# Feed forward: one product of 512 columns for the high weights, a bank for each 128 features, and an addition in the bank

## The diff under test

For the feed forward's up and gate products, the high rows (slab slot 0) and the low rows (now slab slot 9) are read as one operand of 512 columns, so a product of the high weights with both fills a whole bank: the left half holds high by high, the right half high by low. The low weights' products with the high rows are added to the left half. A bank now holds 128 features instead of 256. ScalarE copies the right half to SBUF, and VectorE adds it to the left half in the bank. What follows (convolution, gelu, product, split) works by 128 features.

```diff
+        xn3_parts = (chan(0), chan(9))
+        xn3_both = slab[:, 0:10:9, :]
+
+        def right_half(w, j):
+            return slab[:, 4, 1024 * w + T * j:1024 * w + T * j + T]
...
+            def both_parts(w, tasks, arrive=None):
+                high, low, count = w
+                for m, task in enumerate(tasks):
+                    o, cut = take_bank(task), slice(P * m, P * m + P)
+                    for c in range(DC):
+                        if arrive and m == 0 and c in arrive:
+                            arrive[c]()
+                        if m % 2 == 0 and c == 0:
+                            pe.wait_ge(S("high_ready"), count + m // 2 + 1)
+                        mm(o[:].rearrange("p (a t) -> p a t", a=2), r32(high[:, c, cut]),
+                           r32(xn3_both[:, :, T * c:T * c + T]), start=c == 0, stop=c == DC - 1)
+                    for c in range(DC):
+                        if m % 2 == 0 and c == 0:
+                            pe.wait_ge(S("low_ready"), count + m // 2 + 1)
+                        last = mm(o[:, 0:T], r32(low[:, c, cut]), r32(xn3_parts[0][:, c, :]), start=False,
+                                  stop=c == DC - 1, skip_group_check=True)
+                    full(last, task)
...
             for i in range(6):
-                chan_major(unit(1), xn, [f"fg{i}_0", f"fg{i}_1"], arrive=None if i else as_turned("x3"))
-                chan_major(unit(1), xn, [f"fu{i}_0", f"fu{i}_1"])
+                both_parts(unit(1), [f"fg{i}_{j}" for j in range(4)], arrive=None if i else as_turned("x3"))
+                both_parts(unit(1), [f"fu{i}_{j}" for j in range(4)])
...
+            def copy_right(i, w, j):
+                o = wait_full(act, f"f{'gu'[w]}{i}_{j}")
+                if i:
+                    act.wait_ge(S("halves_added"), 8 * i - 8 + 4 * w + j + 1)
+                A(right_half(w, j), o[:, T:2 * T], ACT.Copy).then_inc(S("right_copied"), 1)
+
+            def hidden_high(i, j):
+                act.wait_ge(S("hid_made"), 4 * i + j + 1)
+                A(r32(hT[:, 4 * i + j, :]), bank(f"fu{i}_{j}")[:, 0:T], ACT.Copy).then_inc(S("hid_high"), 1)
+
             for i in range(6):
-                weights_high(1, f"fg{i + 1}_1" if i < 5 else down[0])
-                wait_read(act, f"fg{i}_0", f"fg{i}_1")
+                for j in range(4):
+                    copy_right(i, 0, j)
+                weights_high(1, f"fg{i + 1}_3" if i < 5 else down[0])
+                wait_read(act, *[f"fg{i}_{j}" for j in range(4)])
                 A(half(5, i % 2), half(5, i % 2), ACT.Gelu_apprx_tanh).then_inc(S("fgelu_ready"), 1)
-                weights_high(1, f"fu{i + 1}_1" if i < 5 else down[1])
-                for j in range(2):
-                    act.wait_ge(S("hid_made"), 2 * i + j + 1)
-                    A(r32(hT[:, 4 * i + 2 * j:4 * i + 2 * j + 2, :].rearrange("p a t -> p (a t)")),
-                      bank(f"fu{i}_{j}")[:, 0:512], ACT.Copy).then_inc(S("hid_high"), 1)
+                for j in range(4):
+                    copy_right(i, 1, j)
+                    if j:
+                        hidden_high(i, j - 1)
+                hidden_high(i, 3)
+                weights_high(1, f"fu{i + 1}_3" if i < 5 else down[1])
...
+            def add_halves(i, w, j):
+                dve.wait_ge(S("right_copied"), 8 * i + 4 * w + j + 1)
+                o = bank(f"f{'gu'[w]}{i}_{j}")
+                tt(o[:, 0:T], o[:, 0:T], right_half(w, j), ALU.add).then_inc(S("halves_added"), 1)
...
-                n = bank_conv([f"fg{i}_0", f"fg{i}_1"], half(5, i % 2), "ffn_w", FFN_W, "ffn_b", 4 * i, "ffn_tap", n)
-                if i:
-                    hidden_low(i - 1)
+                n = gate_conv(i, n)
                 dve.wait_ge(S("fgelu_ready"), i + 1)
-                for j in range(2):
-                    o = wait_full(dve, f"fu{i}_{j}")
-                    hj = half(5, i % 2)[:, 2 * j:2 * j + 2, :].rearrange("p a t -> p (a t)")
-                    tt(o[:], o[:], hj, ALU.mult).then_inc(S("hid_made"), 1)
-            hidden_low(5)
+                for j in range(4):
+                    add_halves(i, 1, j)
+                    dve.wait_ge(S("halves_added"), 8 * i + 4 + j + 1)
+                    o = bank(f"fu{i}_{j}")
+                    tt(o[:, 0:T], o[:, 0:T], half(5, i % 2)[:, j, :], ALU.mult).then_inc(S("hid_made"), 1)
+                    if j:
+                        hidden_low(i, j - 1)
+                hidden_low(i, 3)
```

More of the change, by code:

```diff
@@ L100, in _tasks @@
     for i in range(6):
-        n2 += [f"fg{i}_0", f"fg{i}_1", f"fu{i}_0", f"fu{i}_1"]
+        n2 += [f"f{x}{i}_{j}" for x in "gu" for j in range(4)]
     n2 += [f"dn{u}_{t}" for u in range(2) for t in range(2)]
@@ L134 @@
            "gd1", "gd3", "yb1", "yb3", "mo0_1", "mo1_1"]
-          + [f"f{x}{i}_1" for i in range(6) for x in "gu"]
+          + [f"f{x}{i}_3" for i in range(6) for x in "gu"]
           + ["dn0_1/1", "dn0_1/2", "dn0_1", "dn1_1/1", "dn1_1/2", "dn1_1", "pp1_1", "pg0_1", "pg1_1"])
@@ L1015, in _ @@
                     if u == 0:
-                        wait_read(pe, *[f"fu{2 * k + i}_{j}" for i in range(2) for j in range(2)])
+                        wait_read(pe, *[f"fu{2 * k + i}_{j}" for i in range(2) for j in range(4)])
                     w = unit(1)
@@ L1391, in _ @@
             weights_high(1, "mo1_1")
-            weights_high(1, "fg0_1")
+            weights_high(1, "fg0_3")
             for t in range(TT):
@@ L1396, in _ @@
             take_turned([f"x3t{j}" for j in range(4)], "ffn_norm")
-            weights_high(1, "fu0_1")
+            weights_high(1, "fu0_3")
             down = ["dn0_1/1", "dn0_1/2", "dn0_1", "dn1_1/1", "dn1_1/2", "dn1_1"]
+            def copy_right(i, w, j):
[6 more added lines that the diff above has]
+                A(r32(hT[:, 4 * i + j, :]), bank(f"fu{i}_{j}")[:, 0:T], ACT.Copy).then_inc(S("hid_high"), 1)
             for i in range(6):
-                weights_high(1, f"fg{i + 1}_1" if i < 5 else down[0])
-                wait_read(act, f"fg{i}_0", f"fg{i}_1")
+                for j in range(4):
+                    copy_right(i, 0, j)
+                weights_high(1, f"fg{i + 1}_3" if i < 5 else down[0])
+                wait_read(act, *[f"fg{i}_{j}" for j in range(4)])
                 A(half(5, i % 2), half(5, i % 2), ACT.Gelu_apprx_tanh).then_inc(S("fgelu_ready"), 1)
-                weights_high(1, f"fu{i + 1}_1" if i < 5 else down[1])
-                for j in range(2):
-                    act.wait_ge(S("hid_made"), 2 * i + j + 1)
-                    A(r32(hT[:, 4 * i + 2 * j:4 * i + 2 * j + 2, :].rearrange("p a t -> p (a t)")),
-                      bank(f"fu{i}_{j}")[:, 0:512], ACT.Copy).then_inc(S("hid_high"), 1)
+                for j in range(4):
[4 more added lines that the diff above has]
+                weights_high(1, f"fu{i + 1}_3" if i < 5 else down[1])
             weights_high(1, *down[2:])
@@ L1843, in low_turned @@
             def low_turned(tasks, gain, done):
+                low = xn3_parts[1] if done == 4 else xn_parts[1]
                 for i, task in enumerate(tasks):
@@ L1850, in low_turned @@
                         c = 4 * k + m
-                        ins = stt(r32(xn_parts[1][:, c, P * t:P * t + P]), o[:, P * m:P * m + P], col(gain, c),
+                        ins = stt(r32(low[:, c, P * t:P * t + P]), o[:, P * m:P * m + P], col(gain, c),
                                   r32(xn_parts[0][:, c, P * t:P * t + P]), ALU.mult, ALU.subtract)
@@ L2008, in _, with gate_conv, hidden_low @@
             low_turned([f"x3t{j}" for j in range(4)], "ffn_norm", 4)
-            def hidden_low(i):
-                for j in range(2):
[L2012 to L2015, removed]
+            def add_halves(i, w, j):
+                dve.wait_ge(S("right_copied"), 8 * i + 4 * w + j + 1)
+                o = bank(f"f{'gu'[w]}{i}_{j}")
+                tt(o[:, 0:T], o[:, 0:T], right_half(w, j), ALU.add).then_inc(S("halves_added"), 1)
+            def gate_conv(i, n):
+                dst = half(5, i % 2)
+                for c in range(4):
+                    add_halves(i, 0, c)
+                for lag in range(FFN_W):
+                    for c in range(4):
+                        o, wc = bank(f"fg{i}_{c}"), col("ffn_w", FFN_W * (4 * i + c) + FFN_W - 1 - lag)
+                        if lag == 0:
+                            dve.wait_ge(S("halves_added"), 8 * i + c + 1)
+                            ins = ts(dst[:, c, :], o[:, 0:T], wc, col("ffn_b", 4 * i + c), ALU.mult, ALU.add)
+                        else:
+                            dve.wait_ge(S("ffn_tap"), n + 4 * (lag - 1) + c + 1)
+                            ins = stt(dst[:, c, lag:T], o[:, 0:T - lag], wc, dst[:, c, lag:T], ALU.mult, ALU.add)
+                        if lag == FFN_W - 1:
+                            read(ins, f"fg{i}_{c}")
+                        else:
+                            ins.then_inc(S("ffn_tap"), 1)
+                return n + 8
```

(17 more changed lines are left out.)

## The computation

```python
xn = _rmsnorm(x, ffn_norm[l])
up = xn @ w_up[l]                                                         # 1024 -> 2 x 3072
g_ffn = _causal_dwconv(up[..., :D_FF], ffn_conv_w[l], ffn_conv_b[l])      # width 3
x = x + (jax.nn.gelu(g_ffn) * up[..., D_FF:]) @ w_down[l]                 # 3072 -> 1024
```

## Where the time went without the edit

| | before |
|---|---|
| median of 3 runs | 1780.73 us (1780.62 to 1781.7) |
| the profiled execution | 1782.11 us, span 1780.4 us |
| TensorE (PE) busy | 1384.5 us, 78% |
| VectorE (DVE) busy | 419.2 us, 24% |
| ScalarE (ACT) busy | 426.6 us, 24% |
| GpSimd (POOL) busy | 614.2 us, 34% |
| share of PE in the chain that ended last | 62% |
| share of line 571 (all split products) in that chain | 36% |

### Its profile

The page is one execution under the profiler, slowest core; times in us unless marked ns, Lnnn a source line. Parts: engine busy times, 40 slices in busy tenths (PEclk is TensorE's granted clock), DMA queues, the critical chain, the costliest instruction groups (busy, mean ns, idle before and its releaser), DMA issues.

```text
span 1780.4 us, 21614 instructions
## 1 busy us (share of the span) xinstructions
PE 1384.5 (78%) x9218; PEld 1000.8 (56%) x9218; DVE 419.2 (24%) x883; ACT 426.6 (24%) x524; POOL 614.2 (34%) x493
## 2 busy tenths in 40 slices
PE   7999998676657665766566756655998999899997
PEld 7899986333213321333133313312998988899985
DVE  3994634000000000000000000003309333233202
ACT  4455631000000000000000000003247363534433
POOL 6895880000000000000000000002586868688892
PEclk9999998888778877887788768877899899899998
DMA  9453466999999999999999999997255334455550
GB/s 357 144 190 142 176 239 260 377 429 426 428 428 430 426 430 429 429 426 430 429 427 428 430 429 426 428 424 322 87 174 195 141 121 142 153 184 185 190 189 24
DMA packets 46059, 539.57 MB, mean 303 GB/s; under 512 B 4440, under 2 KB 8544, under 8 KB 14624
## 3 DMA queue, kind: packets, MB, share of 16 engines
q1 hardware_dynamic: 42704, 532.44, 73.5%
q0 software_dynamic: 1184, 3.94, 0.6%
q10 hardware_dynamic: 2096, 2.11, 0.5%
HBM read 537.41 MB, written 1.06 MB: 302 GB/s over the span
## 4 chain that ended last, share of the span: by engine, by line
PE 62%; DMA 28%; DVE 3%; ACT 2%; issue 2%; POOL 1%; SPq 1%; DVEq 0%; ACTq 0%
PE bank L571 36%; DMA ring<-in_w 15%; PE bank L792 13%; DMA slab<-in_w 13%; PE bank L777 6%; PE bank L849 3%; POOL ring_parts L509 1%; SPq L386 1%; PE bank L838 1%; ACT ring_parts L1065 1%; DVE rows_parts L1851 1%; DMA ring<-in_units 0%; PE bank L704 0%; PE bank L804 0%; PE bank L749 0%
## 5 line engine op out<-in xcount | busy, mean ns | idle before, releaser
L509 POOL TENSOR_TENSOR ring_parts<-ring,ring_parts 128x512 fp32r<-128x512 f32 x456 | 600.0, 1356 | 1027.8 <-ACT ring_parts L1065 1027.8
L571 PE MATMUL bank<-slab_parts,ring_parts 128*128 128x256 f32 x3328 | 501.2, 286 | 10.9 <-POOL ring_parts L509 8.4
L571 PEld LDWEIGHTS bank<-slab_parts,ring_parts 128*128 128x128 f32 x3328 | 460.3, 194 | 15.5 <-POOL ring_parts L509 8.8
L792 PE MATMUL bank<-ring,slab 128*32 128x512 f32 x1472 | 254.2, 673 | 169.0 <-DMA slab<-in_w 88.3
L1065 ACT ACTIVATE ring_parts<-ring 128x2048 fp32r<-128x2048 f32 x114 | 211.9, 1911 | 201.1 <-PE bank L571 199.7
L792 PEld LDWEIGHTS bank<-ring,slab 128*32 128x32 f32 x1472 | 68.0, 122 | 340.9 <-issue 339.2
L838 PE MATMUL bank<-ring,slab 128*32 128x512 f32 x752 | 138.6, 721 | 141.4 <-DMA slab<-in_w 71.0
L571 PE MATMUL bank<-rows_parts,ring_parts 128*128 128x256 f32 x752 | 189.0, 288 | 0.0
L571 PE MATMUL bank<-ring_parts,slab_parts 128*128 128x512 f32 (+1 forms) x672 | 162.3, 392 | 9.4 <-issue 5.2
L838 PEld LDWEIGHTS bank<-ring,slab 128*32 128x32 f32 x752 | 37.2, 130 | 226.7 <-issue 226.0
L571 PEld LDWEIGHTS bank<-ring_parts,slab_parts 128*128 128x128 f32 x672 | 127.7, 192 | 37.1 <-issue 5.9
(11 more groups left out here) (293 smaller groups left out, 966.7 us busy)
## 6 DMA issues: line engine op xcount, KB each, us to landing
ring<-in_w SPq DMA_DIRECT2D x143, 2048.0 KB, 19.8
ring<-in_units SPq DMA_DIRECT2D x59, 2048.0 KB, 8.3
slab<-in_w SPq DMA_DIRECT2D x49, 2048.0 KB, 25.4
ring<-in_units SPq DMA_DIRECT2D x2, 1024.0 KB, 9.3
slab<-bias_scratch ACTq DMA_DIRECT2D x2, 1024.0 KB, 6.3
slab<-in_xT SPq DMA_DIRECT2D x1, 1024.0 KB, 5.1
rows<-in_ln_g POOLq DMA_DIRECT2D x2, 512.0 KB, 17.7
slab<-in_x SPq DMA_DIRECT2D x1, 1024.0 KB, 5.1
```

The source lines that it names most:

```text
L509: ins = g.tensor_tensor(r32(w_q), w_q, r32(high_q), ALU.subtract)
L571: return mm(out_, l, r, start=start and first, stop=stop and last)
L792: last = mm(b[CAP * j:CAP * j + CAP, :], xg[:, c, CAP * j:CAP * j + CAP], wt[j][:, c, :], start=c == 0, stop=c == DC - 1, tile_position=(0 ...
```

## On the chip

The edit hardly moved the run time (-0.21%).

The changed kernel takes 1776.85 us (median of 10 runs, 1775.29 to 1780.11), the kernel before 1780.66 us in 10 runs beside it. The ratio is 0.9979, with a 95% interval of 0.9971 to 0.9988: 3.8 us or 0.21% faster.

What follows compares the result with a forecast made beforehand. The prediction took TensorE to bound the feed forward's up products; 384 merged pairs saving 0.013 us each give 5.1 us, with the added copies and additions absorbed, so likeliest 1775.6 us, range 1773.5 to 1779.5.

Steps and rivals of the forecast that it cites:

- TensorE bounds the stage: Up products: TensorE sets the pace from 1530.14 to 1670.07 us, idle only 2.6 us before its first product.
- The price of a merged pair: Up products: each of 384 pairs falls from 0.240 to 0.227 us, saving 5.1 us on the path setting the end.
- The added work is off the path: Up stage: ScalarE's 48 copies and VectorE's 48 additions have room; eight additions cost some 3.5 us in 22 us.
- GpSimd keeps up: Low weights in the up stage: GpSimd needs 10.04 us a unit against TensorE's new 11.1; later high copies should be absorbed.
- The way to a slower kernel: Up stage: GpSimd grows to 12 us a unit, 144 us instead of 139.9, kernel 1785; slower by over 0.2%: 0.08.
- the outcome given 0.72: Whole kernel: faster by over 0.2%, chance 0.72; within 0.2% had 0.20, slower by over 0.2% had 0.08.

## Looking back

### Why the prediction was right, with one term of its sum too large

The main cause of the outcome is that TensorE alone paces the feed forward's up stage, and that each product costs it a fixed time beside its columns. One product of 256 columns is followed by the next after 0.120 us, one of 512 columns after 0.227 to 0.230 us, not 0.240. With 384 pairs merged the stage fell from 139.93 to 135.92 us. With the merged products alone issued in two again, and banks, copies and additions left as in the change, the stage took 139.91 us and the kernel 1781.09 us, ratio to before 0.9999 (0.9990 to 1.0008). So the 4.0 us of the stage are the merging, and with them the 3.8 us by which the kernel became faster. Each product has a weight load of its own, so merging took away 384 loads too (1153 to 769 in the views of the stage); whether the fixed time belongs to the product or to its load no run tells apart.

**TensorE bounds the stage.** This was said, and held: its only idle time was 2.6 us ahead of the first product, before and after.

**The price of a merged pair.** The forecast took the distance of 512-column products from the down products, 0.227 us, and so a gain of 0.013 us for each of 384 pairs, 5.1 us (384 times the rounded 0.013 is 5.0; the single starts of the down products, 226.8 ns apart, give 5.1). Here the long products start 0.230 us apart on average, the gain is 0.010 us, and the stage saved 4.0 us. This is the term that was mis-sized, and the kernel ended 1.2 us above the forecast of 1775.6. The down products run in an unbroken row; the merged ones come in eights behind eight short ones, and their first five distances are stretched by up to 8 ns. After the short run's own small gain this is 0.02 us for each bank, 0.9 us over the stage. Another 0.1 us is missing in the first bank, at the start of the stage, where the clock was granted at 0.50 (1.2 GHz): there 512 columns take 0.427 us and 256 take 0.213, so eight pairs saved nothing.

Three other causes of that missing microsecond were tried. With the operand read in one contiguous piece the stage took 135.86 us, with two pieces near each other 135.87, and without the copies and additions 135.82: none of them is the cause, as the last 46 of the 48 banks, all at the full clock, take 128.49 us in each and in the change. With 16 long products before 16 short ones the stretched distances came once in two banks, not at the second bank's start, and these 46 banks took 128.03 us. With long and short strictly in turn they took 127.57, 2.773 us a bank instead of 2.793: there the distance behind a long product is still 4 to 6 ns longer, but the short ones' are shorter by as much in sum. The whole stage became no shorter in these two orders (136.47 and 135.95 us), because the clock was at its lower level for the first 6.0 us of it instead of 3.8. Why the delay is lost for good only behind a run of short products stays open.

The Trainium skill, on its page "TensorE: Matmul & The Clock Gate", section "Back-to-back issue gap", gives the distance of isolated products as N/2.4 + 2.5 ns at the full clock and N/1.2 at the lower one. At the lower level this trace agrees, with 0.213 and 0.427 us. At the full clock it does not: N/2.4 + 2.5 would be an estimated 109 and 216 ns, and these fp32r products, in a row and each with its own weight load, stand 120 and 227 ns apart. By the fixed 2.5 ns of that section of the Trainium skill the merging would have saved an estimated 384 x 2.5 ns = 1.0 us; the measurement decides, and it is four times that.

**The added work is off the path.** The copies and additions were said to fit beside TensorE. In the stage this held. ScalarE went from 56.5 to 73.7 us of work in the stage and VectorE from 44.5 to 66.4, in 135.9 us. Without the copies and additions the kernel took 1777.46 us, the same as with them within the noise. Yet the sum left out a small cost: by 0.3 us more than before, the changed kernel's time exceeds its profiled span (2.1 us against 1.75), and without the copies and additions this excess is gone (1.77 us). An addition of 256 elements took 0.43 us, where 0.40 had been assumed.

**GpSimd keeps up.** The way to a slower kernel was that GpSimd, which makes the low weights, would grow beyond TensorE's pace. It did not: its work in the stage was 120.0 us before and 119.0 after, and it still waited for ScalarE 24 us.

**The chances.** A gain of 3.8 us is just over the bound of 0.2%, and the interval, 0.12% to 0.29%, lies on both sides of it. With only 0.3% to win, a missing microsecond was enough to bring the result to the edge; that it came out as faster by over 0.2%, the outcome given 0.72, is partly luck.

### What to carry to other kernels

Where TensorE paces a stage without gaps, count its products and not only its columns: each, with its weight load, carries a fixed cost, some 13 ns here (twice 120.0 less 226.8), and two products with the same weights whose operands can be read as one save it once, at the price of an addition elsewhere if the engines there have room. Take the price of a product from a stretch with the same mixture of sizes; a row of equal ones was too favourable here by 0.7% (2.773 us a bank against 2.793). And a gain that is a few tenths of a per cent of the whole is best read from the starts within the stage: among the profiled executions here the stage began at 1524.9 to 1532.2 us, a spread larger than the gain. The stage's length too moves with the clock (136.47 us for one order, with 6.0 us of it at the lower level), so compare stretches at the same granted clock.

### What the runs showed of the hardware that was not expected

- Behind eight or sixteen products of 256 columns the first five distances of 512-column products are longer than 226.7 ns by 7, 8, 2, 6 and 4 ns, and 20 ns of it are not won back. With products of 512 and 256 columns strictly in turn a pair takes 346.7 ns, no more than 226.7 and 120.0.
- An operand of 512 columns in two pieces, even 18,432 columns apart, is read as fast as one in a single piece (128.49 us for the stage's last 46 banks with far pieces, near ones and a single one).
- The fixed cost of a product shows at the full clock alone: at the lower level (granted 0.50) two of 256 columns (0.213 us each) cost what one of 512 does (0.427 us).
- With 48 copies and 48 additions more, the time of an execution exceeds its profiled span by 2.1 us, without them by 1.77.
